# Memory groups in halves, gate bias off TensorE, and expert outputs added into the result by accumulating DMAs

## What was changed

Three parts. (1) The memory group after each of the chunks 0 to 3 is cut into two halves of four of its eight matmuls: the first stays after o(c), the second goes between S(c + 1) and o(c + 1), and the last half behind o(4). ScalarE takes the last value group after the last o. (2) The gate's bias matmuls go: Pool multiplies u by the bias, broadcast over the partitions, and VectorE adds this product to u times the bank. (3) A tensor `total` in HBM begins as the residual; each pass scales its outcome by the weight of its row as it leaves PSUM, and an indirect DMA adds it to the row of its token. Tokens and weights of the slots lie in `marks`, written once by six indirect DMAs; empty slots add to rows behind the result. The gathers and the combination at the end go, and SyncE copies `total` to the outputs.

```diff
-        pool.dma_start(bsr, a["gmlp_b_s"].rearrange("o g t -> o (g t)")).then_inc(sg("bs_loaded"), 16)
+        pool.dma_start(bsr, a["gmlp_b_s"].rearrange("o g t -> (o g t)").partition_broadcast(P)).then_inc(sg("bs_loaded"), 16)
...
         pool.tensor_tensor(kT, kT, X[1], ALU.mult).then_inc(sg("kp_ready"), 1)
+        pool.wait_ge(sg("bs_loaded"), 16)
+        for g in range(4):
+            read(pool, ("u", g))
+            u = uT[:, g * T:(g + 1) * T]
+            o = biased[:, g * T:(g + 1) * T]
+            bias = bsr[:, g * P:(g + 1) * P]
+            pool.tensor_tensor(split(o[:, 0:2 * P], 2), split(u[:, 0:2 * P], 2), bias.unsqueeze(1).broadcast_to([P, 2, P]),
+                               ALU.mult).then_inc(sg("biased"), 1)
+            pool.tensor_tensor(o[:, 2 * P:T], u[:, 2 * P:T], bias[:, 0:TS], ALU.mult).then_inc(sg("biased"), 1)
...
         def move_slots(i):
             pool.wait_ge(sg("turned"), 2 * i + 2)
             load_slots(i + 1)
             for half in range(2):
                 pool.wait_ge(sg(f"ysb_ready{half}"), i + 2)
-            pool.dma_start(slots[bass.ds(i * P, P), :], ysb).then_inc(sg("y_stored"), 16)
+            pool.sem_inc(sg("y_taken"), 1)
+            pool.indirect_dma_start(total, bass.IndirectOffsetOnAxis(mark_sel[:, 0:1].bitcast(I32), 0), ysb, None,
+                                    compute_op=ALU.add).then_inc(sg("y_stored"), 16)
             pool.wait_ge(sg("y_stored"), 16 * i + 16)
+            load_marks(i + 1)
             pool.sem_inc(sg("ysb_free"), 1)
 
         load_slots(0)
+        pool.wait_ge(sg("mark_ready"), 3)
+        for b, (t0, n) in enumerate(BLOCKS):
+            for k in range(2):
+                pool.indirect_dma_start(marks, bass.IndirectOffsetOnAxis(row_at[0:n, k, b:b + 1].bitcast(I32), 0),
+                                        mark[0:n, b, k], None).then_inc(sg("marked"), 16)
+        pool.wait_ge(sg("marked"), 96)
+        load_marks(0)
+        for b, (t0, n) in enumerate(BLOCKS):
+            for k in range(2):
+                read(pool, ("xnat", b, k))
+            pool.dma_start(total[t0:t0 + n], xnat[0:n, b]).then_inc(sg("total_set"), 16)
+        pool.wait_ge(sg("total_set"), 64)
         with pool.Fori(0, E) as i:
             move_slots(i)
...
-        for b, (t0, n) in enumerate(BLOCKS):
-            for k in range(2):
-                pool.indirect_dma_start(picked[0:n, b, k], None, slots,
-                                        bass.IndirectOffsetOnAxis(row_at[0:n, k, b:b + 1].bitcast(I32), 0)) \
-                    .then_inc(sg(f"picked{b}"), 16)
-        for b in range(3):
-            pool.wait_ge(sg(f"picked{b}"), 32)
+        pool.sem_inc(sg("y_final"), 1)
...
             for b, (t0, n) in enumerate(BLOCKS):
-                mm(out[:, t0:t0 + n], vnat[0:n, b, g * P:(g + 1) * P], wsT[0:n, g, 0:n], start=True, stop=False)
-                ins = mm(out[:, t0:t0 + n], ones[0:1, :], bsr[0:1, g * P:g * P + n], start=False, stop=True)
+                ins = mm(out[:, t0:t0 + n], vnat[0:n, b, g * P:(g + 1) * P], wsT[0:n, g, 0:n], start=True, stop=True)
...
             end(ins, ("S", c))
+            if 1 <= c <= 3:
+                memory(*MEMORY_AFTER[c - 1], range(4, 8))
             out = start(("o", c))
...
             if c < 4:
-                memory(*MEMORY_AFTER[c])
+                memory(*MEMORY_AFTER[c], range(0, 4))
+        memory(*MEMORY_AFTER[3], range(4, 8))
         memory_keys(1)
...
+        read(act, ("gate", 3))
         attended(0)
...
         attended(3)
+        attended(4)
         memory_values(1, 1)
-        attended(4)
...
+            act.wait_ge(sg("mark_loaded"), 16 * i + 16)
-            A(ysb[:, 0:512], Y[0], ACT.Copy).then_inc(sg("ysb_ready0"), 1)
+            A(ysb[:, 0:512], Y[0], ACT.Copy, scale=mark_sel[:, 1:2]).then_inc(sg("ysb_ready0"), 1)
...
+            dve.wait_ge(sg("biased"), 2 * g + 2)
-            V.tensor_tensor(head(uT, g), head(uT, g), out[:, 0:T], ALU.mult).then_inc(freed(key), 1)
+            link(V.tensor_tensor(head(uT, g), head(uT, g), out[:, 0:T], ALU.mult))
+            V.tensor_tensor(head(uT, g), head(uT, g), head(biased, g), ALU.add).then_inc(freed(key), 1)
...
+            dve.wait_ge(sg("mark_loaded"), 16 * i + 16)
-            V.tensor_copy(ysb[:, 512:1024], Y[1]).then_inc(sg("ysb_ready1"), 1)
+            V.tensor_scalar(ysb[:, 512:1024], Y[1], mark_sel[:, 1:2], None, ALU.mult).then_inc(sg("ysb_ready1"), 1)
...
-        for b, (t0, n) in enumerate(BLOCKS):
-            dve.wait_ge(sg(f"picked{b}"), 32)
-            x = xnat[0:n, b]
-            link(V.scalar_tensor_tensor(x, picked[0:n, b, 0], gsel[0:n, 2, b:b + 1], x, ALU.mult, ALU.add))
-            V.scalar_tensor_tensor(x, picked[0:n, b, 1], gsel[0:n, 3, b:b + 1], x, ALU.mult, ALU.add) \
-                .then_inc(sg("y_final"), 1)
...
-        for b, (t0, n) in enumerate(BLOCKS):
-            sp.wait_ge(sg("y_final"), b + 1)
-            to = a["y_prompt"][0, t0:t0 + n] if t0 < TP else a["y_sample"][0]
-            sp.dma_start(to, xnat[0:n, b]).then_inc(sg("y_written"), 16)
-        sp.wait_ge(sg("y_written"), 48)
+        sp.wait_ge(sg("y_final"), 1)
+        sp.dma_start(a["y_prompt"][0], total[0:TP]).then_inc(sg("y_written"), 16)
+        sp.dma_start(a["y_sample"][0], total[TP:T]).then_inc(sg("y_written"), 16)
+        sp.wait_ge(sg("y_written"), 32)
```

More of the change, by code:

```diff
@@ L61 @@
 C_BASE = C_SIN + 3 * 32
-NCONST = C_BASE + E
+C_TOK = C_BASE + E
+C_NONE = C_TOK + 3
+NCONST = C_NONE + PASSES + 1
 R_MIX, R_XAT, R_FFN, R_MEM, R_LNG, R_LNB, R_LB0, R_LB1, R_OUT, R_XQ = 0, 16, 32, 48, 64, 68, 72, 76, 80, 81
@@ L90, in constants @@
     c[:, C_BASE:C_BASE + E] = P * np.arange(E)[None, :]
+    c[:, C_TOK:C_TOK + 3] = r[:, None] + np.array([t0 for t0, n in BLOCKS])[None, :]
+    c[:, C_NONE:] = T + (r[:, None] * (PASSES + 1) + np.arange(PASSES + 1)[None, :]) % P
     return c
@@ L147, in build @@
     stat = take(64)
+    mark_none = split(take(2 * (PASSES + 1)), PASSES + 1)
     routr = split(take(KC * E), KC)
@@ L177, in build @@
     wsT = split(take(512), 4)
-    bsr = take(512, 1)
+    bsr = take(512)
     Sp = split(take(512), 4)
@@ L183, in build @@
     oT = X[2]
+    biased = X[2]
     mixedT = [x[:, h * T:(h + 1) * T] for x in (uT, gateT) for h in range(4)]
@@ L277, in build @@
     maxload = take(1)
+    mark = take(12).rearrange("p (b k c) -> p b k c", b=3, k=2)
+    mark_sel = take(2)
     assert top[0] <= ARENA, top[0]
@@ L288, in build @@
     assert top[0] <= ARENA, top[0]
-    picked = view(ring_at, 6 * D).rearrange("p (b k n) -> p b k n", b=3, k=2)
     zeros = prow
     slots = nc.dram_tensor("slots", [(PASSES + 1) * P, D], F32, kind="Internal").ap()
+    marks = nc.dram_tensor("marks", [(PASSES + 1) * P, 2], F32, kind="Internal").ap()
+    total = nc.dram_tensor("total", [T + P, D], F32, kind="Internal").ap()
     KEYS = [(0, 64, 0, 0), (0, 128, 0, 0), (0, 192, 0, 64), (64, 192, 64, 128), (0, 192, 0, 64)]
@@ L720, in _ @@
             pool.wait_ge(sg("slots_cleared"), 16 * n + 16)
+        pool.dma_start(total[T:T + P].rearrange("r (q n) -> r q n", n=P), zeros.unsqueeze(1).broadcast_to([P, D // P, P])) \
+            .then_inc(sg("total_set"), 16)
+        pool.memset(mark_none, 0.0).then_inc(sg("zeros_set"), 1)
+        pool.wait_ge(sg("zeros_set"), 2)
+        pool.tensor_copy(mark_none[:, :, 0].bitcast(I32), const[:, C_NONE:C_NONE + PASSES + 1]).then_inc(sg("zeros_set"), 1)
+        pool.wait_ge(sg("zeros_set"), 3)
+        pool.dma_start(marks.rearrange("(p i) c -> p (i c)", p=P), mark_none.rearrange("p i c -> p (i c)")) \
+            .then_inc(sg("marks_cleared"), 16)
+        pool.wait_ge(sg("marks_cleared"), 16)
         for b, (t0, n) in enumerate(BLOCKS):
@@ L749, in load_slots, with load_marks @@
             pool.dma_start(xsel, slots[bass.ds(i * P, P), :]).then_inc(sg("sel_loaded"), 16)
+        def load_marks(i):
+            pool.dma_start(mark_sel, marks[bass.ds(i * P, P), :]).then_inc(sg("mark_loaded"), 16)
         def move_slots(i):
@@ L897, in _ @@
         pe.wait_ge(sg("ws_loaded"), 16)
-        pe.wait_ge(sg("bs_loaded"), 16)
         transposes("wsT", [(g * P, ws[:, g]) for g in range(4)])
@@ L910, in memory_transposes, with memory @@
                 transposes(("mT", l, g), [(i * P, memn[:, c, (4 * k + i) * P:(4 * k + i + 1) * P]) for i in range(4)])
-        def memory(name, l, c):
+        def memory(name, l, c, chunks=range(KC)):
             if c == 0 and name == "memk":
@@ L915, in memory @@
             w = split(weights(pe, f"{name[3]}{l}"), KC)
-            out = start((name, l, c))
-            for k in range(KC):
+            out = start((name, l, c)) if 0 in chunks else bank[use[(name, l, c)][0]]
+            for k in chunks:
                 ins = mm(out, hT[:, k, c * P:(c + 1) * P], w[:, k], start=k == 0, stop=k == KC - 1)
-            end(ins, (name, l, c))
+            if KC - 1 in chunks:
+                end(ins, (name, l, c))
         def memory_keys(l):
@@ L2192, in _ @@
```

(6 more changed lines are left out.)

## The computation

```python
def gmlp_spatial_gate(u, v, w_s, b_s, ln_g, ln_b):
    ...
    s = jnp.einsum('gts,bcsgd->bctgd', w, vc) + jnp.transpose(b_s[:, :n])[None, None, :, :, None]
    out = jax.nn.gelu(u) * s.reshape(B, L, A_GROUPS, A_GDIM)
    return out.reshape(B, L, A_DIM), v

def memory_kv(mem, g_mem, w_k, w_v, k_g):
    m = rms_norm(mem, g_mem)
    mk = rms_norm((m @ w_k).reshape(B, M, X_HEADS, X_HDIM), k_g)
    mv = (m @ w_v).reshape(B, M, X_HEADS, X_HDIM)
    return mk, mv

def moe_swiglu(h, router, w1, w3, w2):
    logits = (h @ router).astype(F32)
    top_v, top_i = lax.top_k(logits, TOP_K)
    gates = jax.nn.softmax(top_v, axis=-1)
    gate_full = jnp.sum(jax.nn.one_hot(top_i, N_EXPERTS, dtype=F32) * gates[..., None], axis=-2)
    out = jnp.zeros(h.shape, F32)
    for e in range(N_EXPERTS):
        out = out + gate_full[..., e:e + 1] * swiglu(h, w1[e], w3[e], w2[e]).astype(F32)
    return out

# at the end of each layer: x = x + ffn_or_moe(rms_norm(x, norm_ffn))
```

## Baseline

| | |
|---|---|
| median of three runs | 1677.99 us |
| profiled execution | 1681.28 us |
| its span | 1679.7 us |
| PE busy | 1554.7 us (93%) |
| DVE busy | 1075.1 us (64%) |
| ACT busy | 868.3 us (52%) |
| POOL busy | 81.8 us (5%) |
| DMA | 394.07 MB, mean 235 GB/s |
| mean granted TensorE clock | 0.949 |

### One profiled run, no edit

The page is one execution under the profiler, slowest core; times in us unless marked ns, Lnnn a source line. Parts: engine busy times, 40 slices in busy tenths (PEclk is TensorE's granted clock), DMA queues, the critical chain, the costliest instruction groups (busy, mean ns, idle before and its releaser), DMA issues.

```text
span 1679.7 us, 21822 instructions
## 1 busy us (share of the span) xinstructions
PE 1554.7 (93%) x7915; PEld 1284.6 (76%) x7915; DVE 1075.1 (64%) x1030; ACT 868.3 (52%) x957; POOL 81.8 (5%) x96
## 2 busy tenths in 40 slices
PE   4998999889999999889887999999999999999993
PEld 3996556679999973568776888888888888888882
DVE  3666322455444324555545888888888888888884
ACT  3454112344333221534344777777777777777771
POOL 2011000210000002100011000000000000000001
PEclk9999899999999999679877999999999999999996
DMA  8332223486553441301058999999999999999963
GB/s 258 128 124 82 87 102 128 137 241 178 149 149 119 147 175 44 117 1 51 1 190 325 391 392 390 393 393 381 372 381 369 391 359 390 369 385 382 371 235 108
DMA packets 218286, 394.07 MB, mean 235 GB/s; under 512 B 10835, under 2 KB 84134, under 8 KB 218230
## 3 DMA queue, kind: packets, MB, share of 16 engines
q1 hardware_dynamic: 208950, 359.48, 60.1%
q0 software_dynamic: 9280, 33.86, 6.3%
HBM read 368.92 MB, written 24.38 MB: 234 GB/s over the span
## 4 chain that ended last, share of the span: by engine, by line
PE 51%; ACT 2%; DVE 2%; issue 2%; DMA 1%; POOL 1%; POOLq 0%; DVEq 0%; ACTq 0%
PE bank L1191 26%; PE bank L1209 13%; PE bank L825 3%; PE bank L1195 3%; PE bank L1122 1%; PE bank L1219 1%; ACT part L1602 1%; PE bank L802 1%; PE bank L1096 1%; POOL slots L744 1%; PE bank L843 1%; ACT view L1579 0%; DMA view<-slots,view 0%; DVE view L1722 0%; PE bank L1019 0%
## 5 line engine op out<-in xcount | busy, mean ns | idle before, releaser
L2198 DVE TENSOR_TENSOR part<-view,part 128x2048 fp32r<-128x2048 f32 x264 | 604.2, 2291 | 96.4 <-ACT part L1602 95.5
L1602 ACT ACTIVATE part<-view 128x2048 fp32r<-128x2048 f32 x264 | 506.5, 1919 | 138.8 <-PE bank L1191 86.0
L1191 PE MATMUL bank<-part,xg 128*128 128x512 f32 x1920 | 452.2, 393 | 0.7 <-DVE xg L2203 0.7
L1191 PEld LDWEIGHTS bank<-part,xg 128*128 128x128 f32 x1920 | 360.0, 189 | 75.0 <-issue 1.1
L1209 PE MATMUL bank<-part,hidT 128*128 128x512 f32 x1056 | 248.0, 390 | 6.8 <-DVE hidT L2216 6.6
L1209 PEld LDWEIGHTS bank<-part,hidT 128*128 128x128 f32 x1056 | 197.6, 188 | 49.1 <-DVE part L2198 8.1
L1050 PE MATMUL bank<-hT,ffn_w 128*128 128x320 f32 x1056 | 157.4, 311 | 3.2 <-DVE hT L1717 3.1
L1050 PEld LDWEIGHTS bank<-hT,ffn_w 128*128 128x128 f32 x1056 | 156.1, 189 | 4.8 <-issue 3.3
L825 PE MATMUL bank<-h,e_tile 128*128 128x320 f32 x576 | 90.3, 319 | 13.7 <-DVE h L1717 7.7
L825 PEld LDWEIGHTS bank<-h,e_tile 128*128 128x128 f32 x576 | 87.7, 194 | 16.2 <-issue 8.0
L802 PE MATMUL bank<-view,view 128*128 128x128 f32 (+4 forms) x369 | 58.1, 320 | 30.3 <-DMA view<-in_xattn_q_norm 14.6
(11 more groups left out here) (260 smaller groups left out, 1525.2 us busy)
## 6 DMA issues: line engine op xcount, KB each, us to landing
view<-in_moe_w SPq DMA_DIRECT2D x528, 512.0 KB, 6.6
view<-in_ffn_w SPq DMA_DIRECT2D x44, 512.0 KB, 5.1
slots<-view POOLq DMA_DIRECT2D x5, 2560.0 KB, 13.4
view<-in_even_w_in SPq DMA_DIRECT2D x6, 2048.0 KB, 15.2
view<-in_ffn_w SPq DMA_DIRECT2D x8, 1408.0 KB, 6.2
view<-in_attn_w_in SPq DMA_DIRECT2D x3, 2048.0 KB, 8.2
view<-slots POOLq DMA_DIRECT2D x9, 512.0 KB, 6.6
view<-in_xattn_w_k SPq DMA_DIRECT2D x2, 2048.0 KB, 10.7
```

Of the source, the lines that this page charges most:

```text
L1191: ins = mm(H[g][w], xg[x][:, at], part[u % 3][r][:, (2 * c + w) * 512:(2 * c + w + 1) * 512], start=begin and n == 0, stop=done and n == 2)
L1602: A(part[u % 3][0], RAW[u % DEEP], ACT.Copy).then_inc(sg("split_hi"), 1)
L2198: V.tensor_tensor(part[u % 3][1], RAW[u % DEEP], part[u % 3][0].bitcast(F32), ALU.subtract).then_inc(sg("split_lo"), 1)
```

## Forecast, written ahead of the run

TensorE was taken to bound the kernel nearly everywhere the change acts. Gates -5.5, halves -1, end -9 and passes +2 sum to about -13.5 us: 1664.5 us, range 1656 to 1674.

## Measured

Change in run time: -1.3%.

The change takes the kernel from 1678.13 to 1655.47 us (medians of four runs each, 1675.06 to 1680.55 and 1653.97 to 1656.68): a ratio of 0.9866, 95% interval 0.9847 to 0.9884, or 22.7 us less. 1664.5 us was predicted, with 1674 to 1656 as the range, so the gain is larger than the range allowed.

A forecast was written before the change was run, and what follows sets the result against it.

The forecast's parts named there:

- the bias matmuls: Gate stage: TensorE runs back to back, so removing twelve pairs at 0.41 us each saves about 5.5 us.
- The end: From the last eviction on: 27 us before, about 18 us after the change, so 9 us less.
- the scatter: At the end: one scatter with addition, about 1.5 us of issue and 6 us to land.
- the overflow test: At the end: the test whether any expert has more than 128 rows, about 1.5 us.
- the copy: At the end: 1.25 MB between tensors in HBM, estimated at 8 us with its wait.
- The passes: Eight MoE passes: additions read another 0.5 MB per pass and the running total is stored; 2 us lost.
- The strongest counter-case: MoE passes: accumulating rows hold the DMA engines, weights fall behind, 20 us lost, 1684 us; slower given 0.10.
- The halves: Scan: halving the memory groups finds few waits to fill on TensorE; 1 us saved.

## Review

### Why the prediction was wrong: right in direction, 9 us too small

**The main cause of the outcome.** The kernel lost 22.7 us (1678.13 to 1655.47) mostly in two stages: the gates with the two memory value groups between and behind them (29.71 to 17.75 us) and the stretch behind the last matmul (27.68 to 16.18 us). With the gate part alone added to the kernel before, the first stage fell to 17.75 us and the kernel from 1679.89 to 1667.42 us; with the old end put back alone, the end took 28.66 us again.

**The step that failed: the bias matmuls were priced by their own time only.** The prediction took TensorE to run back to back in the gates, so that removing the bias matmuls gives back their own time: 5.5 us for twelve pairs of passes at 0.41 us or, at a low clock, more. As a price of the matmuls that was right: at a granted clock of 1.00 two gates take 4.67 us with them and 1.90 us without, 5.5 us for four. What it put at nothing is the granted clock of the matmuls around them, although it had noted a low clock for some of the pairs. Before, it stood at 0.69 and 0.78 on average in the two value groups, so that part of each ran at the lower level of 1.2 GHz: 10.01 and 8.90 us in place of 6.97. Of the stage's 12.0 us, 6.4 are this, 5.0 in the value groups and the rest in the gates. With the one-row matmuls put back alone, the low clock came back in the first group (9.62 us at 0.72) and not in the second (6.97 us), so its price varies, 3.2 us there. TensorE had no idle time ahead of these falls; what it had done was a run of one-row and 128-row matmuls in turns. With 128-row matmuls of the same number and columns in their place the clock stayed at 1.00. In the scan of the kernel before, where 64 and 128 rows alternate, the groups behind ran at 0.84 and 0.81 in two cases of three, so one row alone is not the condition. The page "TensorE: Matmul & The Clock Gate" of the Trainium skill (section "What's actually happening") says that the clock follows how busy the engine has been of late; the busy share of these rows is full in all the kernels, so no run here confirms or refutes it from that column. The 128-row matmuls also shortened two gates to 3.29 us, against 4.67 us with one row at the same clock, so whether the changes of the row count or the slower sequence that they make lowers the clock stays open.

**The end: priced 2.6 us too dear.** About 18 us were predicted for what is left from the last eviction on; 15.4 us were measured, where the kernel before took 27.0 us. The prediction's own terms (7.5 us to issue and land the scatter, 1.5 us for the overflow test, 8 us for the copy) add up to 17 us, so 1 us of the 18 has no term. The scatter (0.8 us to issue and 6.83 us to land) and the test (1.6 us) were right. The copy of 1.25 MB from HBM to HBM took 6.2 us with its issue and wait, not the 8 us scaled from a clearing store of 2.5 MB that took 13.4 us.

**The passes: next to nothing was paid.** 2 us were set against the gain for the additions and the first stores of the total. The passes took 757.28 us after and 757.67 us before; over all traces the means are 757.8 us with additions (five, 757.1 to 758.6) and 756.8 us without (three, 756.3 to 757.7), about 1 us. The scatter with addition does take longer, 11.0 us in place of 5.6 to land, but of the work on the path only the next pass's eviction waits for it, some 90 us later. The strongest counter-case, 20 us lost as weights fall behind, rested on a DMA share of 0.99, as if the engines had no room. They had: in slices of 41 us they moved up to 411 GB/s after the change, against 393 at most before, and between 1000 and 1041 us of the kernel after the share reads 1.05, at 409 GB/s, while TensorE is busy without a gap.

**The halves: again without the clock.** 1 us was expected from filled waits. The scan chunks gave 1.2 us (53.03 to 51.83), but TensorE's idle time in them fell by only 0.4 us (1.61 to 1.18); the rest is busy time at a higher clock (0.91 to 0.93). The four norm matmuls behind them gave another 1.9 us (4.15 to 2.26). With whole groups they ran near the lower level in all three traces (4.15 to 4.34 us at 0.51 to 0.54), with halves at the full clock in all five (2.26 us). So that the 1 us came close to the 1.2 us of the chunks is luck.

In sum 6.4 us of clock in the gates, 2.5 at the end, 2.4 in the passes and 2.1 in the scan were missing, 13.4 us; 2.3 us went the other way in the remaining stages. From the 13.5 us predicted this gives the 24.6 us by which the traces differ, to rounding. The medians differ by 22.7 us.

**What is not settled.** In a second set on another chip the changed kernel took 1665.60 us (ratio 0.9907, 0.9876 to 0.9937), one execution at 1651.91 us and five near 1665 us, against 1679.89 us before. That gain of 14.3 us lies close to the 13.5 us predicted, but not because the terms were right: in the execution of 1651.91 us the gates with the value groups take 17.75 us and the end 16.08 us there too. It is probable, not shown, that the five others had a long window attention, as the traced executions with the first or the third part undone had (145 to 147 us against 135). Why that stage sometimes stays longer at the lower clock, and whether the change makes it do so more often, was not tried. What the end is worth is shown by its stage alone, 28.66 us with the old end put back against 16.18 us, as the runs of that kernel range from 1662.51 to 1681.35 us, the longest of them with a long window attention.

### What to carry to other kernels

On a TensorE that runs back to back, price a short odd matmul by the matmuls behind it as well: compare equal groups in the trace and look at the granted clock beside each. Bias rows belong on an engine that waits; if they must stay on TensorE, try giving them the row count of their neighbours, which here halved their price (1.4 us in place of 2.8 us per two gates). Additions of results into HBM by a DMA cost next to nothing here (about 1 us over eight passes), because the sum is needed much later, and they shorten the end, because the combination that stood behind the last pass is done while the passes run.

### What the runs showed of the hardware

- A matmul whose row count differs from that of the one before starts its weight load only with itself: pairs of passes are 0.41 us apart, against 0.22 us at equal counts, where the load starts 0.11 us ahead. The page "TensorE: Matmul & The Clock Gate" of the Trainium skill (section "The mechanism") has, in one sentence, weight loads overlap with running matmuls only where the row groups differ, and in another lets a load into a background weight buffer run ahead too. These traces disagree with the first as it stands, since loads of 128 rows run ahead of matmuls of 128 rows; they agree with the second as far as they go.
- The granted clock fell on a TensorE without idle time in its rows (a mean of 0.69 in a group of 16 passes behind one-row and 128-row matmuls in turns, 0.81 and 0.84 behind 64 and 128 rows in turns), and it stayed at 1.00 with 128-row matmuls in place of the one-row ones. It does not fall each time: one group of four and one of three stayed at 1.00.
- A scatter of 128 rows of 4 KB with addition landed in 6.8 us behind the last pass, without a weight stream beside it, and in a median of 11.0 us over all passes, most of them beside the weight stream; the passes got about 1 us longer in all, which is within the spread of the traces.
- The DMA share of the profile is no measure of room left: it reads 1.05 in a stretch of 41 us at 409 GB/s.
- Copies of 1 MB and 256 KB from HBM to HBM, issued one behind the other, each landed 5.1 to 5.2 us after their issue.
